# A projection in units of 512 columns, with the contraction as the outer loop

## The chip, the core and the metric

The kernel runs on one NeuronCore of a Trainium2 chip. Its engines run their own instruction queues in order and meet only at semaphores: TensorE (PE in the profile) multiplies, ScalarE (ACT), VectorE (DVE) and GpSimd (POOL) work on elements, SyncE (SP) and ScalarE issue DMAs. The metric is the device time of one execution in microseconds (us), lower is better. It is given as the median of several runs; a profile is one further execution.

## What is computed

An encoder layer on 1536 tokens (a sequence of 1024 and one of 512) of width 1024. Cut to what matters here:

```python
h = rmsnorm(x, norm_pre)
p = h @ w_in                      # (1536, 1024) @ (1024, 9744)
q_m, k_m, v_m, o_m, z_m, if_raw, q_a, k_a, v_a, z_a, g_m, g_a = split(p)
# two branches: an mLSTM in both directions, and grouped-query attention with rotary positions
merged = sigmoid(g_m) * (y_mem @ w_mo) + sigmoid(g_a) * (y_att @ w_ao)
y = rmsnorm(x + merged @ w_out, norm_final)
```

The change touches only the first stage: the norm, the product with `w_in`, and what runs beside it. Every product in it is made of three matmuls, high x high, high x low and low x high: each float32 operand is split into a high part (the value rounded to the fp32r format) and a low part (the rest).

## The kernel before

The kernel is four stages one after the other, with a barrier between them: `project`, `attend`, `mlstm`, `finish`. `project` takes the time up to about 1358 us of the profile.

**What `project` does.** The 12 token tiles of 128 tokens are normalised, transposed on TensorE (eight 128x128 transposes into two banks) and split into `act_hi` (ScalarE's copy, "act high") and `act_lo` (VectorE's subtraction, "act low"), which stay in SBUF. The 9744 columns of `w_in` are taken in 38 units of 256 columns (`WCOL`); unit 0 has 16 gate columns more (272). A unit's weights come as one DMA into `raw`, are split into `w_hi` (VectorE, "high"; GpSimd for unit 0) and `w_lo` (GpSimd, "low"), each with two slots for whole units, eight slices of the contraction each.

**Two kinds of unit.** In a token-major unit (18 of them, unit 0 included) a token tile is the stationary operand and 256 weight columns are moving. In a feature-major unit (20) 128 weight columns are stationary and 512 tokens are moving. Both make six groups ("group") with one accumulator bank of 512 columns each: a token-major group is two token tiles, a feature-major one a row of 128 features by 512 tokens. Inside a group the eight contraction slices follow each other, three matmuls each, into the same bank. ScalarE evacuates a bank when its group is done ("evacuate") and issues a store after three.

**The order** of all work beside it is written by hand in `project_plan`: each step has a tick, each engine's list is sorted by it, and each engine then runs its list in order. A tick is one group, some 5.6 us. Unit 0 is special: tile t is normalised, transposed (at tick t/2 - 0.6) and multiplied (at tick t/2) while it arrives. Beside the units run the gate preparation (four exchanges through DRAM on the SP queue, tick 7 to 20) and from tick 40 on the rotary work for the attention ("load tile" to "store stack"), one token tile each 14 ticks.

```python
        at("pe", tick - 0.6, "transpose", t)      # tick = t / 2
        at("act", tick - 0.55, "act high", t)
        at("dve", tick - 0.5, "act low", t)
        at("pe", tick, "first unit", t)
        at("act", tick + 0.6, "first out", t)
```

Of the kernel before, what the change touches and what calls it, by code (L numbers as in the profile page):

```python
# [11 lines left out]
P = 128  # L12
# [99 lines left out]
WCOL = 256  # L112
NIF = 4 * HM
GROUPS = TT // 2
HALFG = GROUPS // 2
ROPE_AT, ROPE_STEP = 40, 14
# [23 lines left out]
def project_plan():  # L140
# [6 lines left out]
    for t in range(TT):  # L147
        tick = t / 2
        at("sp", tick - (4.5 if t < 3 else 2.9), "load x", t)
        at("act", tick - 2.0, "square", t)  # L150
        at("dve", tick - 1.8, "mean", t)
        at("act", tick - 1.7, "root", t)
        at("dve", tick - 1.5, "norm", t)
# [10 lines left out]
    for u in range(1, len(units)):  # L164
        start = GROUPS * (u - 1)
        at("sp", start - 3.5 if u > 2 else (1.0, 5.3)[u - 1], "load weights", u)
        for k in range(KT):
            at("dve", start + 0.2 + 0.25 * k + (3.0 if u == 1 else 0), "high", u, k)
            at("pool", start + 0.3 + 0.25 * k + (3.0 if u == 1 else 0), "low", u, k)
        for n in range(GROUPS):  # L170
            at("pe", GROUPS * u + n, "group", u, n)
            at("act", GROUPS * u + n + 1.05, "evacuate", u, n)
    for engine, tick, kind in (
            ("dve", 7.2, "gate inputs"), ("pe", 8.1, "gate rows"), ("act", 8.6, "soft"), ("dve", 9.3, "cumulate"),
            ("sp", 9.8, "send totals"), ("sp", 10.4, "fetch totals"), ("dve", 11.1, "offsets"),
            ("sp", 11.6, "send offsets"), ("sp", 12.2, "fetch offsets"), ("dve", 12.9, "maxima"),
            ("sp", 13.5, "send peaks"), ("sp", 14.1, "fetch peaks"), ("dve", 14.8, "peak offsets"),
            ("sp", 15.3, "send peak offsets"), ("sp", 15.9, "fetch peak offsets"), ("dve", 16.6, "stabilise"),
            ("act", 17.2, "gate exponents"), ("sp", 17.5, "store max"), ("pe", 18.1, "gate columns"),
            ("dve", 18.6, "columns out"), ("sp", 19.3, "store columns")):  # L180
        at(engine, tick, kind)
    at("sp", 20.3, "load gains")
    at("pool", 22.0, "swap gains")
    for t in range(TT):
        base = ROPE_AT + ROPE_STEP * t
        for engine, tick, kind in (
                ("sp", 0.0, "load tile"), ("dve", 1.4, "tables"), ("act", 1.3, "rope square"), ("dve", 1.7, "sum squares"),
                ("act", 2.3, "rope root"), ("dve", 2.4, "cosine"), ("pool", 2.3, "sine"), ("dve", 2.7, "invert"),
                ("dve", 3.4, "add"), ("pool", 3.9, "rope normalise"), ("act", 4.8, "rope high"), ("dve", 5.4, "rope low"),
                ("sp", 6.2, "store v")):  # L190
            at(engine, base + tick, kind, t)
        for f in range(RBANKS):
            tick = base + 6.6 + f
# [8 lines left out]
def project(nc, x, w_in, norm_pre, b_if, rope, q_gain, k_gain, p_feat, p_tok, stacks, v_stacks, neg_max, columns, bounce):  # L202

    with Scope(nc, "a") as sc:
# [38 lines left out]
        x_loaded, raw_loaded, gain_loaded = sc.sems("x_loaded", 3), sc.sem("raw_loaded"), sc.sem("gain_loaded")  # L243
# [5 lines left out]
        first_hi, hi_made, lo_made, acc_full = (sc.sem(n) for n in ("first_hi", "hi_made", "lo_made", "acc_full"))  # L249
# [32 lines left out]
        def groups_before(u):  # L282
            return 0 if u == 0 else TT + GROUPS * (u - 1)

        def uses_before(u):
            return 0 if u == 0 else TT // NB + u - 1
# [4 lines left out]
        def half_of(u, n):  # L291
            return (2 * u + n // HALFG) % 2

        nc.all_engine_barrier()
        with nc.Block() as block:

            @block.sync
            def _(sp):
# [5 lines left out]
                for _, _, kind, n in plan["sp"]:  # L304
# [5 lines left out]
                    elif kind == "load weights":  # L310
                        u = n[0]
                        col = units[u][1] if u else C_IF
                        if u:
                            sp.wait_ge(lo_made, CREDIT + KT * u)
                        sp.dma_start(raw[:, :, 0:width(u)], w_cols[:, :, col:col + width(u)]).then_inc(raw_loaded, 16)
# [45 lines left out]
                    elif kind == "load tile":  # L361
# [4 lines left out]
                        else:  # L366
                            for s in range(2):
                                sp.wait_ge(stored[s], CREDIT + 16 * (W_A + 2 * W_KV) // WCOL)
# [20 lines left out]
            def _(pool):  # L389
# [5 lines left out]
                for _, _, kind, n in plan["pool"]:  # L395
                    if kind == "first high":
                        k = n[0]
                        pool.wait_ge(raw_loaded, CREDIT + 16)
# [1561 lines left out]
```

## Time and profile before

| | |
|---|---|
| median of 3 runs | 2586.27 us (2585.47 to 2586.95) |
| the profiled execution | 2584.93 us, of which the span is 2583.1 us |
| TensorE busy | 2427.8 us |
| VectorE, ScalarE, GpSimd busy | 1099.3, 915.0, 834.4 us |
| end of the projection's last evacuation | 1351.3 us |
| first instruction of the next stage's loads | 1358.40 us |

How to read it: a matmul's row has a duration that overlaps its successors (a 512-column matmul shows some 390 ns but the next begins 230 ns later), so spacings between starts, or between evacuations, tell the time, and the busy column does not. L numbers are lines of the kernel.

### The profile page before, as it was taken

The page shows a single profiled execution, that of the slowest core. Times are in us where ns is not written, and L with a number is a line of the kernel's source. Part 1 is how long each engine was busy: PE and PEld are TensorE (multiplying, and loading weights), DVE is VectorE, ACT ScalarE, POOL GpSimd, SP SyncE. Part 2 cuts the span into 40 slices and gives each one's busy share as a digit, 9 for nine tenths or more (in the row PEclk, how much of TensorE's full clock was granted, in tenths as well). Part 3 has the DMA queues.
Part 4 walks back from the last instruction along what each step waited for, and adds up shares of the span by engine and source line. Part 5 has one row for each costly group of instructions (what it writes and reads, how often), then busy time and mean ns, then how long its engine had stood idle before and what let it go on. Part 6 is the DMA issues. An engine that isn't in the chain of part 4 may idle for free. (4 is left out here: it accounts for less than half of the span.)

```text
span 2583.1 us, 37333 instructions
## 1 busy us (share of the span) xinstructions
PE 2427.8 (94%) x14357; PEld 2119.0 (82%) x14357; DVE 1099.3 (43%) x1959; ACT 915.0 (35%) x1708; POOL 834.4 (32%) x724
## 2 busy tenths in 40 slices
PE   6999999999999999999997998989869995999998
PEld 6999998888999998888875777777658884888887
DVE  5211222232322233222106888888768883113322
ACT  5111111111211212212116877777767773211121
POOL 2111222132322233212105777767600002533320
PEclk9999999999999999999998999999989997999999
DMA  4322233333333233332214233231055544743332
GB/s 152 99 77 92 83 112 107 123 110 111 100 104 124 95 112 115 115 116 90 86 49 151 88 105 111 80 100 37 15 167 172 176 130 144 257 167 126 118 139 82
DMA packets 203610, 292.96 MB, mean 113 GB/s; under 512 B 9296, under 2 KB 145328, under 8 KB 203440
## 3 DMA queue, kind: packets, MB, share of 16 engines
q1 hardware_dynamic: 169168, 230.41, 27.8%
q10 hardware_dynamic: 34272, 60.31, 6.3%
q8 instruction: 104, 1.70, 0.3%
q14 instruction: 66, 0.54, 0.1%
HBM read 183.53 MB, written 107.15 MB: 113 GB/s over the span
## 5 line engine op out<-in xcount | busy, mean ns | idle before, releaser
L407 POOL TENSOR_TENSOR a_w_lo<-a_raw,a_w_hi 128x256 fp32r<-128x256 f32 (+1 forms) x304 | 242.0, 825 | 881.8 <-DVE a_w_hi L503 881.2
L727 PE MATMUL a_acc<-a_w_hi,a_act_hi 128*128 128x256 f32 (+1 forms) x1728 | 488.5, 283 | 0.7 <-POOL a_w_lo L407 0.7
L728 PE MATMUL a_acc<-a_w_lo,a_act_hi 128*128 128x256 f32 (+1 forms) x1728 | 487.8, 282 | 0.0
L729 PE MATMUL a_acc<-a_w_hi,a_act_lo 128*128 128x256 f32 (+1 forms) x1728 | 487.6, 282 | 0.0
L678 ACT ACTIVATE a_stage<-a_acc 128x512 f32<-128x512 f32 x222 | 132.7, 598 | 821.8 <-PE a_acc L729 821.7
L728 PE MATMUL a_acc<-a_act_lo,a_w_hi 128*128 128x512 f32 x960 | 381.1, 397 | 0.0
L727 PE MATMUL a_acc<-a_act_hi,a_w_hi 128*128 128x512 f32 x960 | 380.6, 396 | 0.0
L729 PE MATMUL a_acc<-a_act_hi,a_w_lo 128*128 128x512 f32 x960 | 376.8, 392 | 0.0
L1487 POOL TENSOR_TENSOR t_prob<-t_prob,t_rsum 128x1024 f32<-128x1024 f32 (+1 forms) x192 | 308.5, 1610 | 123.2 <-DVE t_rsum L1507 123.2
L727 PEld LDWEIGHTS a_acc<-a_w_hi,a_act_hi 128*128 128x128 f32 x1728 | 327.4, 189 | 1.0 <-POOL a_w_lo L407 1.0
L729 PEld LDWEIGHTS a_acc<-a_w_hi,a_act_lo 128*128 128x128 f32 x1728 | 327.8, 190 | 0.0
L728 PEld LDWEIGHTS a_acc<-a_w_lo,a_act_hi 128*128 128x128 f32 x1728 | 325.3, 188 | 0.0
L503 DVE CAST a_w_hi<-a_raw 128x256 fp32r<-128x256 f32 x296 | 167.2, 624 | 257.9 <-PE a_acc L729 257.6
L1503 DVE TENSOR_REDUCE t_nmax<-t_scr 128x1 f32<-128x1024 f32 (+1 forms) x192 | 199.0, 1036 | 94.6 <-PE t_scr L1566 94.5
L727 PEld LDWEIGHTS a_acc<-a_act_hi,a_w_hi 128*128 128x128 f32 x960 | 181.3, 189 | 42.4
L1513 DVE TENSOR_TENSOR t_pt_lo<-t_flip,t_pt_hi 128x512 fp32r<-128x512 f32 x320 | 206.5, 678 | 18.2 <-issue 10.3
L729 PEld LDWEIGHTS a_acc<-a_act_hi,a_w_lo 128*128 128x128 f32 x960 | 180.3, 188 | 40.6
L728 PEld LDWEIGHTS a_acc<-a_act_lo,a_w_hi 128*128 128x128 f32 x960 | 180.3, 188 | 38.3
L1566 PE MATMUL t_scr<-t_k,t_q 128*128 128x512 f32 x640 | 183.9, 402 | 27.2 <-DMA t_k<-stacks 18.2
L1575 PE MATMUL t_flip<-t_ident,t_prob 128*128 128x128 f32 x1280 | 183.4, 276 | 25.4 <-DVE t_pt_lo L1513 25.1
L1534 ACT ACTIVATE t_prob<-t_scr,t_nmax 128x1024 f32<-128x1024 f32 (+1 forms) x192 | 187.7, 977 | 48.0 <-DVE t_nmax L1503 32.4
L1575 PEld LDWEIGHTS t_flip<-t_ident,t_prob 128*128 128x128 f32 x1280 | 149.2, 141 | 66.5 <-DVE t_pt_lo L1513 32.2
(207 smaller groups left out, 3989.3 us busy)
## 6 DMA issues: line engine op xcount, KB each, us to landing
a_raw<-w_in SPq DMA_DIRECT2D x37, 1024.0 KB, 5.1
p_feat<-a_stage ACTq DMA_DIRECT2D x40, 768.0 KB, 3.5
p_tok<-a_stage ACTq DMA_DIRECT2D x36, 768.0 KB, 3.9
stacks<-a_flat SPq DMA_DIRECT2D x72, 256.0 KB, 2.4
t_q<-stacks SPq DMA_DIRECT2D x8, 1536.0 KB, 6.6
t_k<-stacks SPq DMA_DIRECT2D x16, 768.0 KB, 9.2
m_raw<-p_feat SPq DMA_DIRECT2D x24, 512.0 KB, 4.1
f_stage<-p_feat SPq DMA_DIRECT2D x12, 1024.0 KB, 6.9
```

What stands on the lines that cost most here:

```text
L407: nc.gpsimd.tensor_sub(w_lo[cut], raw[:, k, 0:width(u)], w_hi[cut].bitcast(F32)).then_inc(lo_made, 1)
L503: nc.vector.tensor_copy(w_hi[:, u % 2, k, 0:WCOL], raw[:, k, 0:WCOL]).then_inc(hi_made, 1)
L678: nc.scalar.activation(stage[:, s, g % HALFG, :], acc[g][:], units[u][2]).then_inc(evacuated[g], 1)
L727: nc.tensor.matmul(out, stat_hi, mov_hi, start=first, stop=False)
L728: nc.tensor.matmul(out, stat_hi, mov_lo, start=False, stop=False)
L729: return nc.tensor.matmul(out, stat_lo, mov_hi, start=False, stop=last)
L1487: nc.gpsimd.tensor_mul(prob[n % 3][:, 0:w], prob[n % 3][:, 0:w], rsum[:, 1, n % 4:n % 4 + 1].to_broadcast([P, w])).then_inc(normed, 1)
L1503: nc.vector.tensor_reduce(out=nmax[:, n % 4:n % 4 + 1], in_=scr[n % 2][:, 0:w], axis=AX.X, op=ALU.max, negate=True).then_inc(max_made, 1)
L1513: nc.vector.tensor_sub(pt_lo[b][place(m, i)], flip[x % FLIPS][:], pt_hi[b][place(m, i)].bitcast(F32)).then_inc(lo_made[x % FLIPS], 1)
L1534: nc.scalar.activation(prob[n % 3][:, 0:w], scr[n % 2][:, 0:w], ACT.Exp, bias=nmax[:, n % 4:n % 4 + 1], accum_out=rsum[:, 0, n % 4:n % 4 + ...
L1566: ins = nc.tensor.matmul(scr[n % 2][:, i * CH:(i + 1) * CH], q_t[s][:, hd % 2, q * P:(q + 1) * P], k_t[s][:, part, keys], start=(part == 0 ...
L1575: ins = nc.tensor.transpose(flip[x % FLIPS][:, j, :], prob[n % 3][:, (4 * i + j) * P:(4 * i + j + 1) * P], ident[:])
```

## The change

- Units have 512 columns: 19 instead of 38. Unit 0 (now 16 + 512 columns) is made in two parts per token tile, 272 and 256 columns, each with its own bank; a tile's turn in it lasts one tick instead of half a tick.
- All later units run with the contraction as the outer loop: a unit is two halves, a half is eight steps (`STEP` = 0.75 tick), a step is one contraction slice into all six banks, three matmuls each. The six banks of a half are all complete in its last step.
- `w_hi` and `w_lo` are rings of nine slices of 528 columns. A slice of a coming unit is made when the one nine before it has been used in the second half of its unit (`slice_free`), or the unit is done (`acc_full`).
- Weights come as pairs of slices, four DMAs a unit, into `raw` with room for two pairs. The high copies of unit 0 move from GpSimd to ScalarE.
- Stores are by quarters of the tokens, or by 128 features, from two stage buffers of three banks' width.
- Ticks of the gate work move to 13 to 25, those of the rotary work to one token tile each 12 ticks from tick 48.

```diff
-WCOL = 256
+WCOL = 512
+HALFW = WCOL // 2
+HALFT = TT // 2
+SPAN = 12
+STEP = SPAN / 2 / KT
+SLICES = 9
+ROPE_AT = 4 * SPAN
...
-        tick = t / 2
-        at("sp", tick - (4.5 if t < 3 else 2.9), "load x", t)
...
-        at("pe", tick - 0.6, "transpose", t)
-        at("act", tick - 0.55, "act high", t)
-        at("dve", tick - 0.5, "act low", t)
-        at("pe", tick, "first unit", t)
-        at("act", tick + 0.6, "first out", t)
-    units = projection_units()
-    at("sp", -4.45, "load weights", 0)
+        at("sp", t - (8.0 if t < 3 else 3.9), "load x", t)
+        at("act", t - 2.9, "square", t)
+        at("dve", t - 2.7, "mean", t)
+        at("act", t - 2.6, "root", t)
+        at("dve", t - 2.5, "norm", t)
+        at("pe", t - 0.6, "transpose", t)
+        at("act", t - 0.55, "act high", t)
+        at("dve", t - 0.5, "act low", t)
+        at("pe", t, "first unit", t)
+        at("act", t + 1.1, "first out", t)
     for k in range(KT):
-        at("pool", -2.0 + 0.1 * k, "first high", k)
-        at("pool", -1.95 + 0.1 * k, "low", 0, k)
...
+        if k % 2 == 0:
+            at("sp", (-7.9, -6.9, -2.8, -2.7)[k // 2], "load weights", 0, k)
+        at("act", (-3.0, -3.0, -2.2, -2.2, -1.7, -1.7, -1.6, -1.6)[k] + 0.01 * k, "first high", k)
+        at("pool", -2.5 + 0.1 * k, "low", 0, k)
+    for u in range(1, len(projection_units())):
+        start = SPAN * u
         for k in range(KT):
...
+            ready = start - (5.9 if u > 1 else 0.0) + STEP * k if k else start - 6.2
+            if k % 2 == 0:
+                at("sp", ready - (2.2 if u > 1 or k else 2.0), "load weights", u, k)
+            at("dve", ready, "high", u, k)
+            at("pool", ready + 0.1, "low", u, k)
+            for half in range(2):
+                at("pe", start + SPAN / 2 * half + STEP * k, "step", u, half, k)
+        for half in range(2):
+            for b in range(NB):
+                at("act", start + SPAN / 2 * (half + 1) - STEP + STEP / NB * (b + 1) + 0.1, "evacuate", u, half, b)
...
-        w_hi = sc.sb("w_hi", [P, 2, KT, NIF + WCOL], F32R)
-        w_lo = sc.sb("w_lo", [P, 2, KT, NIF + WCOL], F32R)
-        raw = sc.sb("raw", [P, KT, NIF + WCOL])
-        stage = sc.sb("stage", [P, 2, HALFG, CH])
+        w_hi = sc.sb("w_hi", [P, SLICES, NIF + WCOL], F32R)
+        w_lo = sc.sb("w_lo", [P, SLICES, NIF + WCOL], F32R)
+        raw = sc.sb("raw", [P, 2, 2, NIF + WCOL])
+        stage = sc.sb("stage", [P, 2, NCH, CH])
...
+        def await_slice(eng, u, k):
+
+            was = KT * u + k - SLICES
+            if was >= 0:
+                v, j = was // KT, was % KT
+                if v == 0 or j == KT - 1:
+                    eng.wait_ge(acc_full, CREDIT + groups_before(v + 1))
+                else:
+                    eng.wait_ge(slice_free, CREDIT + (KT - 1) * (v - 1) + j + 1)
...
+                        pair = (KT * u + k) // 2
+                        if pair >= 2:
+                            sp.wait_ge(lo_made, CREDIT + 2 * (pair - 1))
...
                     elif kind == "first unit":
                         t = n[0]
-                        if t >= NB:
-                            pe.wait_ge(evacuated[t % NB], CREDIT + 1)
                         s = slice(t * P, (t + 1) * P)
...
+                        for part, cut in enumerate((slice(0, NIF + HALFW), slice(NIF + HALFW, NIF + WCOL))):
+                            b = (2 * t + part) % NB
+                            if t >= NB // 2:
+                                pe.wait_ge(evacuated[b], CREDIT + 2 * t // NB)
                             for k in range(KT):
...
+                                if part == 0 and k % 4 == 0:
+                                    pe.wait_ge(act_lo_made[k // 4], CREDIT + t + 1)
...
+                    elif kind == "step":
+                        u, half, k = n
+                        i = ring(u, k)
+                        if half == 0:
+                            pe.wait_ge(lo_made, CREDIT + KT * u + k + 1)
+                        for b in range(NB):
+                            if k == 0:
+                                pe.wait_ge(evacuated[b], CREDIT + uses_before(u, half))
+                            if units[u][0]:
+                                s = slice((HALFT * half + b) * P, (HALFT * half + b + 1) * P)
+                                last = three(acc[b][:], act_hi[:, k, s], act_lo[:, k, s],
+                                             w_hi[:, i, 0:WCOL], w_lo[:, i, 0:WCOL], k == 0, k == KT - 1)
```

## Rows read from the trace of the kernel before

**Rows 1.** The page, busy time of the engines.
```profile
PE 2427.8 (94%) x14357; PEld 2119.0 (82%) x14357; DVE 1099.3 (43%) x1959; ACT 915.0 (35%) x1708; POOL 834.4 (32%) x724
```

**Rows 2.** Windows: length, busy PE, PEld, DVE, ACT, POOL, granted clock, DMA share, GB/s.
```profile
0.00:72.00 72.00, 51.07 (x389) 50.51 (x390) 35.56 (x70) 34.74 (x86) 19.11 (x35) 1.00 0.45 151
...
1250.64:1284.00 33.36, 33.36 (x145) 27.07 (x144) 4.99 (x8) 3.60 (x6) 5.91 (x8) 1.00 0.22 80
```

**Rows 3.** All waits of TensorE from 0 to 1352: total, times, longest us.
```profile
PE a_flip L741 <- DVE a_flat L489: 16.8, 1, 16.8
PE a_flip L741 <- DVE a_act_lo L496: 3.4, 1, 3.4
PE a_acc L727 <- POOL a_w_lo L407: 0.7, 1, 0.7
```

**Rows 4.** Timeline of ScalarE (start, duration): one unit of each kind.
```profile
174.42 0.60 ACT L678 ACTIVATE a_stage<-a_acc 128x512 f32<-128x512 f32 x1 [5.08 <-PE a_acc L729]
...
208.50 0.60 ACT L678 ACTIVATE a_stage<-a_acc 128x512 f32<-128x512 f32 x1 [5.08 <-PE a_acc L729]
...
1250.64 0.60 ACT L678 ACTIVATE a_stage<-a_acc 128x512 f32<-128x512 f32 x1 [4.96 <-PE a_acc L729]
...
1284.00 0.60 ACT L678 ACTIVATE a_stage<-a_acc 128x512 f32<-128x512 f32 x1 [4.96 <-PE a_acc L729]
```

**Rows 5.** Timeline of VectorE in the last stage: first and last of eight evacuations.
```profile
2200.26 0.69 DVE L1836 TENSOR_TENSOR f_stage<-f_stage,f_acc 128x512 f32<-128x512 f32 x1 [4.23 <-PE f_acc L108]
...
2238.34 0.69 DVE L1836 TENSOR_TENSOR f_stage<-f_stage,f_acc 128x512 f32<-128x512 f32 x1 [4.75 <-PE f_acc L108]
```

**Rows 6.** Timeline of TensorE at the start; transposes are L741.
```profile
22.13 1.94 PE L741 MATMUL a_flip<-a_ident,a_flat 128*128 128x128 f32 x8 [3.37 <-DVE a_act_lo L496]
23.72 0.57 PE L727 MATMUL a_acc<-a_w_hi,a_act_hi 128*128 128x272 f32 x1
...
24.32 0.43 PE L729 MATMUL a_acc<-a_w_hi,a_act_lo 128*128 128x272 f32 x1
...
27.04 0.43 PE L729 MATMUL a_acc<-a_w_hi,a_act_lo 128*128 128x272 f32 x1
...
28.99 0.39 PE L727 MATMUL a_acc<-a_w_hi,a_act_hi 128*128 128x272 f32 x1 [0.74 <-POOL a_w_lo L407]
...
29.47 1.03 PE L741 MATMUL a_flip<-a_ident,a_turn 128*128 128x128 f32 x8
...
33.37 1.04 PE L741 MATMUL a_flip<-a_ident,a_flat 128*128 128x128 f32 x8
34.16 0.37 PE L727 MATMUL a_acc<-a_w_hi,a_act_hi 128*128 128x272 f32 x1
```

**Rows 7.** The same stretch on ScalarE ("act high") and VectorE ("act low").
```profile
34.01 1.09 ACT L659 ACTIVATE a_act_hi<-a_flip 128x512 fp32r<-128x512 f32 x2 [0.29 <-PE a_flip L741]
...
21.29 1.29 DVE L496 TENSOR_TENSOR a_act_lo<-a_flip,a_act_hi 128x512 fp32r<-128x512 f32 x2 [0.76 <-ACT a_act_hi L659]
...
34.63 1.29 DVE L496 TENSOR_TENSOR a_act_lo<-a_flip,a_act_hi 128x512 fp32r<-128x512 f32 x2 [1.15 <-ACT a_act_hi L659]
```

**Rows 8.** ScalarE's squares of tiles 0, 1; x loads before 60; GpSimd in the last stage.
```profile
12.48 1.06 ACT L650 ACTIVATE a_flat<-a_st 128x1024 f32<-128x1024 f32 x1 [2.80 <-DMA a_st<-x]
...
17.38 1.06 ACT L650 ACTIVATE a_flat<-a_st 128x1024 f32<-128x1024 f32 x1 [2.24 <-DMA a_st<-x]
...
a_st<-x SPq DMA_DIRECT2D x12, 512.0 KB, 3.7
...
2191.48 5.03 POOL L1790 TENSOR_TENSOR f_w_lo<-f_raw,f_w_hi 128x512 fp32r<-128x512 f32 x4 [5.78 <-ACT f_w_hi L1806]
```

**Rows 9.** Timeline from the end of the projection to the next stage.
```profile
1351.42 0.34 ACTq L640 DMA_DIRECT2D p_feat<-a_stage  x1
...
1358.40 0.37 SPq L1454 DMA_DIRECT2D t_q<-stacks  x1
```

**Rows 10.** Timeline of VectorE: ends of "cumulate" and of "stabilise".
```profile
93.32 0.42 DVE L523 TENSOR_TENSOR_SCAN a_cum<-a_ones,a_log_f 64x128 f32<-64x128 f32 x1
...
125.69 0.35 DVE L562 SCALAR_TENSOR_TENSOR a_edge<-a_m_loc,a_peak,a_edge 128x128 f32<-128x128 f32 x1
```

More of the change, by code:

```diff
@@ L173, in project_plan @@
-    for engine, tick, kind in (
[L174 to L180, printed above, removed]
+        at("sp", t - (8.0 if t < 3 else 3.9), "load x", t)
@@ new lines, in project_plan @@
+    for engine, tick, kind in (
+            ("dve", 13.2, "gate inputs"), ("pe", 14.1, "gate rows"), ("act", 14.6, "soft"), ("dve", 15.3, "cumulate"),
+            ("sp", 15.8, "send totals"), ("sp", 16.4, "fetch totals"), ("dve", 17.1, "offsets"),
+            ("sp", 17.6, "send offsets"), ("sp", 18.2, "fetch offsets"), ("dve", 18.9, "maxima"),
+            ("sp", 19.5, "send peaks"), ("sp", 20.1, "fetch peaks"), ("dve", 20.8, "peak offsets"),
+            ("sp", 21.3, "send peak offsets"), ("sp", 21.9, "fetch peak offsets"), ("dve", 22.6, "stabilise"),
+            ("act", 23.2, "gate exponents"), ("sp", 23.5, "store max"), ("pe", 24.1, "gate columns"),
+            ("dve", 24.6, "columns out"), ("sp", 25.3, "store columns")):
@@ L181, in project_plan @@
         at(engine, tick, kind)
-    at("sp", 20.3, "load gains")
-    at("pool", 22.0, "swap gains")
+    at("sp", 26.3, "load gains")
+    at("pool", 28.0, "swap gains")
     for t in range(TT):
-        base = ROPE_AT + ROPE_STEP * t
+        base = ROPE_AT + SPAN * t
         for engine, tick, kind in (
[L187 to L190, printed above, removed]
+                ("sp", 0.3, "load tile"), ("dve", 1.5, "tables"), ("act", 1.6, "rope square"), ("dve", 2.0, "sum squares"),
+                ("act", 2.4, "rope root"), ("dve", 2.5, "cosine"), ("pool", 2.5, "sine"), ("dve", 2.9, "invert"),
+                ("dve", 3.6, "add"), ("pool", 4.0, "rope normalise"), ("act", 4.7, "rope high"), ("dve", 5.4, "rope low"),
+                ("sp", 6.3, "store v")):
@@ L660, in _ @@
                                 .then_inc(act_hi_made[half], 1)
+                    elif kind == "first high":
+                        k = n[0]
+                        act.wait_ge(raw_loaded[k // 2 % 2], CREDIT + raw_count(0, k))
+                        nc.scalar.activation(w_hi[:, k, :], raw_of(0, k), ACT.Copy).then_inc(first_hi, 1)
                     elif kind == "first out":
                         t = n[0]
-                        b, half = t % NB, t // GROUPS
-                        act.wait_ge(acc_full, CREDIT + t + 1)
@@ L665, in _ @@
-                        nc.scalar.activation(gate_tok[:, t, :], acc[b][:, 0:NIF], ACT.Copy).then_inc(gates_taken, 1)
-                        nc.scalar.activation(stage[:, half, t % GROUPS // 2, t % 2 * WCOL:(t % 2 + 1) * WCOL],
-                                             acc[b][:, NIF:NIF + WCOL], ACT.Copy).then_inc(evacuated[b], 1)
-                        if t % GROUPS == GROUPS - 1:
+                        s, place = t // NCH % 2, t % NCH
+                        if place == 0 and t >= 2 * NCH:
+                            act.wait_ge(stored[s], CREDIT + 16)
@@ L677, in _ @@
-                        act.wait_ge(acc_full, CREDIT + groups_before(u) + g + 1)
-                        nc.scalar.activation(stage[:, s, g % HALFG, :], acc[g][:], units[u][2]).then_inc(evacuated[g], 1)
-                        if g % HALFG == HALFG - 1:
-                            for i in range(g - HALFG + 1, g + 1):
-                                act.wait_ge(evacuated[i], CREDIT + uses_before(u) + 1)
-                            send_half(u, g)
+                        u, half, b = n
+                        s = b // NCH
@@ new lines, in _ @@
+                        if b % NCH == 0:
+                            act.wait_ge(stored[s], CREDIT + 16 * (2 * u + half))
+                        act.wait_ge(acc_full, CREDIT + groups_before(u) + NB * half + b + 1)
+                        nc.scalar.activation(stage[:, s, b % NCH, :], acc[b][:], units[u][2]).then_inc(evacuated[b], 1)
+                        if b % NCH == NCH - 1:
+                            for i in range(b - NCH + 1, b + 1):
+                                act.wait_ge(evacuated[i], CREDIT + uses_before(u, half) + 1)
+                            send(u, 2 * half + s)
```

136 lines of the change are left out of this document (55 added, 81 removed).

## Prediction

> **What bounds the kernel now.** I read the page first: TensorE is busy for 94% of the span [rows 1]. Then the windows of the projection: TensorE is busy throughout at a granted clock of 1.00, while VectorE and ScalarE each need 3.6 to 5.0 us of a 33.4 us unit [rows 2]. Last the waits: in the whole projection TensorE waited three times, 16.8, 3.4 and 0.7 us, all before 30 us [rows 3]. So the projection is a plain sum of matmul spacings, and the change can only pay by shorter spacings or cost by new waits. The spacing is read from evacuations, since a matmul row's own duration overlaps the next one.
>
> A token-major unit of 256 columns takes 34.08 us for 288 matmuls, 0.1183 us each; a feature-major unit takes 33.36 us for 144 matmuls of 512 columns, 0.2317 us each [rows 4]. Both are steady over the seventeen and twenty units of their kind.
>
> **Part 1: wider matmuls.** Sixteen of the seventeen later token units become eight of 512 columns; the seventeenth joins the first unit as its second part, still at 256. That removes 4608 matmuls of 256 columns and adds 2304 of 512: 16 x 34.08 = 545.3 us become 2304 x 0.2317 = 533.8 us, so -11.5 us. Feature units keep their 2880 matmuls of 512, merely regrouped, at nothing. The trace shows no token-major matmul of 512 columns in this stage. Bounds: in the last stage, with other tile sizes, seven evacuations at 24 matmuls each take 38.08 us, 0.2267 us a matmul [rows 5]; twice the 256-column spacing would be 0.2367. That is -23.0 us to 0. I take 0.2317: same stage, same activation tiles, weight rows that again are an odd multiple of 64 bytes (1088, then 2112).
>
> The Trainium skill, "TensorE: Matmul & The Clock Gate", section "Back-to-back issue gap", gives columns/2.4 ns plus 2.5 ns, that is 109.2 and 215.8 ns for 256 and 512 columns. The trace has 118.3 and 231.7; by the page's rule the gain would be 2.5 ns on each of 2304, or 5.8 us instead of 11.5.
>
> **Part 2: order inside the first unit.** This is where I expect the gain to be lost. Before, a token tile's turn lasts half a tick and its transposes stand 0.6 tick ahead, so the queue reads transposes of t+1, then matmuls of t. The turn now lasts a full tick but the transposes still stand only 0.6 ahead: the queue reads matmuls of t, transposes of t+1, matmuls of t+1. TensorE must then wait for its own transposes to pass through ScalarE and VectorE. In the rows: transposes start at 33.37, ScalarE's copy at 34.01 (+0.64), VectorE's subtraction at 34.63 (+0.62) [rows 6, 7]; a matmul that waited for such a subtraction started 0.84 after its start (21.29 to 22.13) [rows 6, 7]. Sum 2.10 us. Without a wait the matmuls follow the transposes by 0.79 (33.37 to 34.16). So 1.31 us idle per tile, for tiles 1 to 11: +14.4 us. Bounds: nothing if something else hid it, but behind the transposes TensorE's queue holds only the waiting matmuls; 1.5 us each, +16.5, if the second half of the tile also arrives late. It does not: its subtraction ends 0.6 later, under the first twelve matmuls (1.5 us). ScalarE and VectorE are free in time: the turn lasts about 8 us (2.10 + 3.11 for 24 matmuls of 272, which is 29.47 to 33.37 less 0.79 [rows 6], + 2.84 for 24 of 256), their work per tile about 4.
>
> **Part 3: the start.** Weights now come in pairs of slices into a buffer of two pairs; pair 2 (slices 4 and 5) is issued when slices 0 and 1 are split, pair 3 when 2 and 3 are. All eight high copies move from GpSimd to ScalarE, and ScalarE's queue holds high copies 6 and 7 and the square and root of x tile 2 ahead of the high copy of activation tile 0. Step by step, from rows 8 unless said: x tile 0 is there at 12.5; 1600 KB more are there at 17.4, so the first weight pair (544 KB) at about 14.2. Two high copies at 0.60 [rows 4]: 15.4. Square to root of tile 0, as before some 2.7 with its table load: 18.1. High copies 2 and 3: 19.2; lows 2 and 3 at 1.26 each: 21.3. Pair 3 issued there and landed after 3.7 to 5: about 25.5. High copies 6 and 7, square and root of tile 2: 28.4. High copy of activation tile 0 (0.62) and its subtraction (0.84): first matmul at about 30.0, against 23.72 before [rows 6]. The first 24 matmuls took 5.75 then (23.72 to 29.47) with 0.74 of waiting for weights, now 5.0: 35.0. So 5.5 us later, and the transposes of tile 1 (0.79 and some 0.08 of re-entry) are still to come: +6.4 us. At the start the spacing is 0.227 (24.32 to 27.04, twelve matmuls) instead of 0.13 [rows 6], which may last some matmuls longer. Bounds by that and by the landing of the two pairs: +4 to +9.
>
> **Part 4: entry of unit 1.** The ring has one free slice, so slice 0 of unit 1 is ready early, and slices 1 to 7 can be made only once the first unit is done. TensorE spends 18 x 0.2317 = 4.17 us on slice 0. VectorE's high copy of 512 columns is some 0.6 to 1.2, GpSimd's low 1.26 to 1.5 [rows 8]: ready after 1.9 to 2.8. Cost 0, cover 1.4 us; without it, up to 2 us once. Later slices need 2 to 3 us of work per 4.17 us step and are made eight steps before use: 33 us of cover, over a 4 to 5 us load. Here the SP queue matters: the loads of unit 2 stand between the gate exchanges, which last 32.4 us from VectorE's 93.32 to 125.69 [rows 10]. In the new queue VectorE's "maxima" stands behind the high copy of slice 1 of unit 2, which waits for the first step of unit 1's second half, nine steps or 37.5 us into the unit, and "stabilise" behind that of slice 6, fourteen steps or 58.4 us in. From there: high copy 0.8, stabilise 1.5, table load and two exponentials 1.9, so the gate exponents are done 62.6 us in; ScalarE's evacuations behind them are due from 63.3 on (fifteen steps and 0.7) and wanted 3.5 later. Cost 0, up to +4 once.
>
> **Part 5: evacuation in bursts.** Six banks now fill within one step, 0.695 us apart, and bank 0 is wanted again 3.47 us after it is full. ScalarE needs 0.60 per bank [rows 4], about 0.4 to issue a store after three, and 1.28 for a table load: bank 0 is free after about 2.1, bank 3 after 4.5 (wanted after 5.6), bank 5 after 5.7 (wanted after 6.9). Cost 0, cover 1.1 us; before, a bank had some 27 us. Rope's steps on ScalarE end well before (a chain of about 23 us, started 0.2 tick into the unit, against 5.475 ticks of 5.56). If the cover were short by 0.5 us at each of 36 half-unit ends: +18.
>
> **Part 6: the end.** The last evacuation's store was issued at 1351.42 and the next stage began at 1358.40 [rows 9]. Now the store before it is issued only some 2 us earlier and shares the DMA engines: +0.5 us (0 to 2). Semaphores (two more), the renamed ticks and the doubled packet size lie beside all this: 0.
>
> **Sum.** -11.5 + 14.4 + 6.4 + 0.5 = +9.8 us. The profiled execution took 2584.93 us (span 2583.1), giving 2594.7; the median is 1.34 above it, so I predict 2596.1 us. A measurement here tells about 0.2% (5.2 us) from no change.
>
> **Rivals.**
> *Spacing depends on layout, and gains more* (the other sign). The last stage's 0.2267 [rows 5] shows that 512 columns can be faster. If only the token units reach it: -23.0, total -1.7, 2584.6. If feature units do too, another 2880 x 0.005 = -14.4: 2570.2. It decides (faster by over 5.2) from a mean spacing of 0.2288 over all 5184. Against: the rows' stride mod 128 bytes stays what it was. 16%, half of it faster.
> *No gain by width*: spacing 0.2367; total +21.3, 2607.6. 8%.
> *Bursts stall*: +18, 2614. For: cover fell from 27 us to about 1; against: the sum above. 6%.
> *Ring or gate chain late once*: +4, 2600 (to 2604). 8%.
> *The first unit's chain is hidden after all*: +9.8 - 14.4, 2581.7. 4%.
> *Clock*: idle gaps let it fall. The Trainium skill, the same page, section "A second HAM failure mode: psum-queue depth-cycling", tells of a kernel whose cycling through banks idled TensorE often enough for that. The trace has low-clock matmuls only after idle stretches of many us [rows 3, 6]; each of the 48 matmuls of a tile's turn at the low clock would cost about 0.1 us, so one turn 4.8 and 2601 for one. 2%.
> *Forecast* (spacing near 0.2317, chain exposed, late start): 56%, 2589 to 2603.
>
> Slower by over 0.2%: 8 + 6 + 8 + 2 and nearly all of the 56, 0.74. Within: half of the first rival, the hidden chain in part, the forecast's lower edge, 0.17. Faster: 0.09. The range 2583 to 2607 leaves out the far layout case and the bursts; its ends are near the layout's 2584.6 and the width's 2607.6.
>
> **What the new profile should show.** TensorE's waits: eleven of about 1.3 us, released by VectorE's subtraction (line of "act low"), and none with the evacuations as releaser. First projection matmul near 30 us; first unit over near 126 us, where the old kernel had finished units 0 and 1 at 105.9. Token units of 66.7 us (evacuation to evacuation), feature units the same. A token unit of 65.3 means the layout rival, 68.2 no gain by width. Waits of L727-like matmuls on the ScalarE evacuation mean the bursts; on GpSimd, the ring. Most likely to be wrong: the 5 ns per matmul, since each ns is 2.3 us, and the landing times at the start.

## The result, and the profile after

The changed kernel took 2600.19 us (median of five runs, 2595.14 to 2602.99) against 2586.27 (2585.47 to 2586.95): a ratio of 1.0048 over all runs, with a 95% interval of 1.0037 to 1.0059 (the two medians alone give 1.0054). It is slower by half a per cent. The prediction was 2596.1, range 2583 to 2607. The profiled execution took 2600.64 us with a span of 2598.8, 15.7 more than before.

First the page of the new kernel, then all waits of TensorE in the projection (total, times, longest us).

```profile
PE 2423.3 (93%) x12053; PEld 2010.2 (77%) x12053; DVE 990.4 (38%) x1807; ACT 909.9 (35%) x1718; POOL 795.6 (31%) x564
```

```profile
PE a_flip L769 <- DVE a_flat L510: 20.2, 1, 20.2
PE a_acc L755 <- DVE a_act_lo L517: 19.8, 12, 8.3
PE a_acc L755 <- POOL a_w_lo L428: 2.8, 1, 2.8
```

Against [rows 3]: the wait on VectorE's subtraction came once before and now comes twelve times, once at the start (8.3 us) and eleven times in the first unit, 1.05 us each. The wait on GpSimd's low part lasts 2.8 us and stands in unit 1; the old kernel's one of 0.7 stood in its first unit. No evacuation holds TensorE up.

The next rows are one turn of the first unit, from the new kernel's timeline (start, duration). They answer to [rows 6, 7].

```profile
30.45 0.56 PE L755 MATMUL a_acc<-a_w_hi,a_act_hi 128*128 128x272 f32 x1 [8.28 <-DVE a_act_lo L517]
...
39.12 1.03 PE L769 MATMUL a_flip<-a_ident,a_flat 128*128 128x128 f32 x8
39.75 1.08 ACT L677 ACTIVATE a_act_hi<-a_flip 128x512 fp32r<-128x512 f32 x2 [7.17 <-PE a_flip L769]
40.38 1.29 DVE L517 TENSOR_TENSOR a_act_lo<-a_flip,a_act_hi 128x512 fp32r<-128x512 f32 x2 [8.03 <-ACT a_act_hi L677]
...
41.12 0.39 PE L755 MATMUL a_acc<-a_w_hi,a_act_hi 128*128 128x272 f32 x1 [0.97 <-DVE a_act_lo L517]
...
47.07 1.04 PE L769 MATMUL a_flip<-a_ident,a_turn 128*128 128x128 f32 x8
...
63.04 1.03 PE L769 MATMUL a_flip<-a_ident,a_flat 128*128 128x128 f32 x8
```

From transposes to matmul takes 2.00 us (39.12 to 41.12), and a turn some 8.0 (three turns from 39.12 to 63.04 are 23.92). The first matmul of unit 1 starts at 127.17, where the old kernel began its unit 2, the same amount of work, at 105.75: 21.4 us behind.

Then unit 1. These are VectorE, GpSimd and TensorE around the 2.8 us wait, and two windows (length, busy PE, PEld, DVE, ACT, POOL, granted clock, DMA share, GB/s).

```profile
144.97 0.76 DVE L523 CAST a_w_hi<-a_raw 128x512 fp32r<-128x512 f32 x2
157.01 0.15 DVE L479 TENSOR_TENSOR_SCAN a_before<-a_ones,a_totals 4x7 f32<-4x7 f32 x1 [11.28 <-issue]
...
157.63 0.76 DVE L523 CAST a_w_hi<-a_raw 128x512 fp32r<-128x512 f32 x2
...
158.14 2.62 POOL L428 TENSOR_TENSOR a_w_lo<-a_raw,a_w_hi 128x512 fp32r<-128x512 f32 x2 [10.01 <-DVE a_w_hi L523]
...
159.57 0.79 PE L755 MATMUL a_acc<-a_w_hi,a_act_hi 128*128 128x512 f32 x1 [2.78 <-POOL a_w_lo L428]
160.16 0.63 PE L756 MATMUL a_acc<-a_w_lo,a_act_hi 128*128 128x512 f32 x1
160.59 0.63 PE L757 MATMUL a_acc<-a_w_hi,a_act_lo 128*128 128x512 f32 x1
```

```profile
160.00:165.00 5.00, 5.00 (x17) 3.94 (x17) 0.00 (x0) 2.16 (x4) 0.76 (x1) 0.71 0.38 105
165.00:170.00 5.00, 5.00 (x24) 4.03 (x23) 0.22 (x1) 2.48 (x4) 0.00 (x0) 1.00 0.83 318
```

VectorE stood idle for 11.3 us in its step "offsets" until sums came back from DRAM. The high copy of slice 7 of unit 1 was the next entry of its queue, so the slice was ready at 159.5, and TensorE had waited for it since 156.8. Behind that wait the matmuls started 0.43 us apart instead of 0.23: the granted clock was at 1.2 GHz instead of 2.4 for 3.4 us (17 matmuls in a window that holds 24). The first half of unit 1 took 38.17 us instead of 33.4.

The steady units, read from ScalarE's evacuations. The first three rows are token-major half units, the last two feature-major; they answer to [rows 4].

```profile
229.27 1.92 ACT L706 ACTIVATE a_stage<-a_acc 128x512 f32<-128x512 f32 x3 [29.68 <-PE a_acc L757]
...
262.70 1.92 ACT L706 ACTIVATE a_stage<-a_acc 128x512 f32<-128x512 f32 x3 [29.36 <-PE a_acc L757]
...
296.11 1.92 ACT L706 ACTIVATE a_stage<-a_acc 128x512 f32<-128x512 f32 x3 [29.35 <-PE a_acc L757]
...
1260.84 1.92 ACT L706 ACTIVATE a_stage<-a_acc 128x512 f32<-128x512 f32 x3 [29.16 <-PE a_acc L757]
...
1294.05 1.92 ACT L706 ACTIVATE a_stage<-a_acc 128x512 f32<-128x512 f32 x3 [28.89 <-PE a_acc L757]
```

A token half takes 33.42 us, 0.2321 us a matmul, so 66.84 for what were two units of 34.08. A feature half takes 33.21, 0.2306 a matmul, where 33.36 stood before. The end answers to [rows 9]: 6.91 us from the last store to the next stage, 6.98 before.

```profile
1364.66 0.34 ACTq L658 DMA_DIRECT2D p_feat<-a_stage  x1
1371.57 0.37 SPq L1485 DMA_DIRECT2D t_q<-stacks  x1
```

The next stage begins 13.2 us later (1358.40 to 1371.57), and this adds up: +21.4 by the end of the first unit, +4.8 in unit 1 (38.17 against 33.4), -10.6 for eight token units (8 x (68.16 - 66.84)), -2.9 for twenty feature halves (20 x 0.145) make +12.7; the other 0.5 is in small steps. The remaining 2.5 of 15.7 lie behind the projection, in stages that the change doesn't touch. There the clock falls where TensorE waits for a new batch, and it fell for longer: from the start of the next stage on TensorE was at 1.2 GHz for 98.3 us in the old kernel's profile and for 114.5 in the new one's. The same place of the attention stage, the kernel before first, then the new one:

```profile
1610.00:1615.00 5.00, 1.59 (x9) 1.37 (x9) 1.10 (x2) 1.27 (x3) 0.00 (x0) 0.96 1.01 416
1615.00:1620.00 5.00, 4.87 (x19) 3.52 (x18) 4.49 (x9) 3.50 (x6) 2.94 (x2) 0.70 0.16 60
```

```profile
1625.00:1630.00 5.00, 1.69 (x4) 1.38 (x5) 1.34 (x2) 1.26 (x3) 0.00 (x0) 0.72 1.01 412
1630.00:1635.00 5.00, 5.00 (x19) 4.00 (x18) 3.57 (x7) 3.00 (x6) 2.93 (x2) 0.60 0.11 43
```

### The profile page after: what moved, and what is told of

The parts are those of the page before. It is cut to its first block and busy times, and to the rows that moved or that the text cites. A ratio compares the mean times of both kernels' runs of the same rounds, so it can differ in the third digit from the quotient of the medians.

```text
span 2598.8 us, 32306 instructions
## 1 busy us (share of the span) xinstructions
PE 2423.3 (93%) x12053; PEld 2010.2 (77%) x12053; DVE 990.4 (38%) x1807; ACT 909.9 (35%) x1718; POOL 795.6 (31%) x564
## 5 line engine op out<-in xcount | busy, mean ns | idle before, releaser
L428 POOL TENSOR_TENSOR a_w_lo<-a_raw,a_w_hi 128x512 fp32r<-128x512 f32 (+1 forms) x152 | 198.9, 1310 | 890.9 <-DVE a_w_hi L523 882.2
L755 PE MATMUL a_acc<-a_w_hi,a_act_hi 128*128 128x512 f32 (+1 forms) x960 | 363.2, 378 | 22.6 <-DVE a_act_lo L517 19.8
L523 DVE CAST a_w_hi<-a_raw 128x512 fp32r<-128x512 f32 x144 | 61.1, 426 | 798.4 <-PE a_acc L757 787.5
L756 PE MATMUL a_acc<-a_w_lo,a_act_hi 128*128 128x512 f32 (+1 forms) x960 | 358.7, 374 | 0.0
L757 PE MATMUL a_acc<-a_w_hi,a_act_lo 128*128 128x512 f32 (+1 forms) x960 | 358.7, 374 | 0.0
L706 ACT ACTIVATE a_stage<-a_acc 128x512 f32<-128x512 f32 x216 | 119.8, 599 | 520.4 <-PE a_acc L757 516.7
L755 PEld LDWEIGHTS a_acc<-a_w_hi,a_act_hi 128*128 128x128 f32 x960 | 182.0, 190 | 58.4 <-POOL a_w_lo L428 11.9
L757 PEld LDWEIGHTS a_acc<-a_w_hi,a_act_lo 128*128 128x128 f32 x960 | 182.1, 190 | 34.2
L756 PEld LDWEIGHTS a_acc<-a_w_lo,a_act_hi 128*128 128x128 f32 x960 | 182.3, 190 | 32.4
```

The costliest lines, as they stand in the source:

```text
L428: nc.gpsimd.tensor_sub(w_lo[cut], raw_of(u, k), w_hi[cut].bitcast(F32)).then_inc(lo_made, 1)
L755: nc.tensor.matmul(out, stat_hi, mov_hi, start=first, stop=False)
L756: nc.tensor.matmul(out, stat_hi, mov_lo, start=False, stop=False)
L757: return nc.tensor.matmul(out, stat_lo, mov_hi, start=False, stop=last)
```

## The experiments

Each time is a median; the ratio is to the old kernel on the same chip, over all runs, with its 95% interval. "Next stage" is the start of the stage after the projection in the profile: 1358.40 before, 1371.57 after.

### One cause at a time

**ahead** moves the transposes and their two splits half a turn forward.

```diff
-        at("pe", t - 0.6, "transpose", t)
-        at("act", t - 0.55, "act high", t)
-        at("dve", t - 0.5, "act low", t)
+        at("pe", t - 1.1, "transpose", t)
+        at("act", t - 1.05, "act high", t)
+        at("dve", t - 1.0, "act low", t)
```

> The new kernel with the transposes of each activation tile, their high copy and their subtraction half a turn earlier in the three queues, so that TensorE's queue reads transposes of t+1, matmuls of t. Theory (the exposed chain is what the first unit costs): the eleven waits of about 1.05 us by the subtraction go, TensorE waits about 11.5 us less in the first unit, and the time falls from 2600.2 to about 2588.7. Rival (another limit, ScalarE's two evacuations per tile or the square and root of later tiles, lies right behind the chain): the same eleven waits carry another releaser and the time falls by less than 3 us, to 2597 or more.

2581.51 us, ratio 0.9981 (0.9972 to 0.9990); next stage 1352.72, 18.9 us earlier. That is more than expected. Waits of TensorE in the projection of this run, and two of its turns:

```profile
PE a_flip L769 <- DVE a_flat L510: 20.2, 1, 20.2
PE a_flip L769 <- DVE a_act_lo L517: 6.8, 1, 6.8
PE a_acc L755 <- POOL a_w_lo L428: 2.2, 1, 2.2
```

```profile
37.46 1.04 PE L769 MATMUL a_flip<-a_ident,a_turn 128*128 128x128 f32 x8
44.17 1.03 PE L769 MATMUL a_flip<-a_ident,a_flat 128*128 128x128 f32 x8
50.88 1.03 PE L769 MATMUL a_flip<-a_ident,a_flat 128*128 128x128 f32 x8
```

The eleven waits are gone and a turn takes 6.71 us instead of 8.0: 1.3 a turn, although the trace put only 1.05 down as a wait. The difference is in how the trace counts: it counts idle time from the end of the transposes' row, 1.04 us long, but a matmul that waits for nothing starts 0.79 us after the row's start (33.37 to 34.16 in [rows 6]). These 0.25 us are lost too, and stand in no wait. The first turn gained 3.0: tile 1's transposes ran under the start's wait, and the slow spacing of the first matmuls, 0.227 us, ended after nine instead of 27, so that the first 24 took 4.1 us instead of 5.6. In all the first unit ended 16.7 us earlier, at 110.43. Another 2.1 came from unit 1, where a stall of 2.2 us remained and the clock did not fall.

**ring** moves one step of VectorE's queue behind the high copy of slice 7.

```diff
-            ("sp", 15.8, "send totals"), ("sp", 16.4, "fetch totals"), ("dve", 17.1, "offsets"),
+            ("sp", 15.8, "send totals"), ("sp", 16.4, "fetch totals"), ("dve", 17.3, "offsets"),
```

> The new kernel with one number changed: VectorE's step offsets, which waits for sums that come back from DRAM, stands behind the high copy of slice 7 of unit 1 instead of ahead of it. Theory (queue order, not work, stalls unit 1, and the stall also drops the clock for 3.4 us at 159.7): TensorE's wait of 2.8 us on GpSimd's low part goes and with it the clock dip, worth 1.7 us, so 4.5 us less: 2595.7. Rival A (the dip has another cause): only the 2.8 go, 2597.4, and the granted clock still falls in unit 1. Rival B (the slice's load or GpSimd was late itself): the wait stays, 2600.

2595.45 us, ratio 1.0039 (1.0025 to 1.0053). The theory held: the wait on GpSimd is gone, the clock stayed at 1.00 in unit 1, and its first half took 33.61 us instead of 38.17. The next stage began at 1366.15, 5.4 earlier; 0.9 of it had been gained by the end of the first unit, where nothing was changed.

**start** puts tile 0's split ahead of what waits for the last weight pair.

```diff
-        at("act", t - 0.55, "act high", t)
-        at("dve", t - 0.5, "act low", t)
+        at("act", t - 0.55 if t else -1.57, "act high", t)
+        at("dve", t - 0.5 if t else -1.52, "act low", t)
```

> The new kernel with the high copy and the subtraction of activation tile 0 ahead of high copies 6 and 7 and of the square and root of x tile 2 in ScalarE's queue, and ahead of the normalisation of tile 1 in VectorE's. Theory (the late start is a matter of what stands ahead of that copy, which waits for the last weight pair): first matmul at about 24.7 instead of 30.45 us, at most 0.7 us of waiting for slices 6 and 7, so about 5 to 5.7 us less, 2594.5 to 2595.2. Rival (the weights themselves are the limit): the first matmul starts early but the eighteenth waits for slices 6 and 7 until about 30, and less than 3 us is won.

2592.10 us, ratio 1.0017 (1.0008 to 1.0026), 8.1 less than the new kernel, where at most 5.7 were expected.

```profile
24.50 0.56 PE L755 MATMUL a_acc<-a_w_hi,a_act_hi 128*128 128x272 f32 x1 [2.28 <-DVE a_act_lo L517]
29.84 0.40 PE L755 MATMUL a_acc<-a_w_hi,a_act_hi 128*128 128x272 f32 x1 [0.60 <-POOL a_w_lo L428]
```

First matmul at 24.50 instead of 30.45, 0.60 us of waiting for the late slices: the 5.9 us were queue order. The next stage began at 1363.43, 8.1 earlier, as this run had a stall of 2.1 us in unit 1 without a fall of the clock.

**own** puts the new order into the old kernel.

```diff
-        at("pe", tick - 0.6, "transpose", t)
-        at("act", tick - 0.55, "act high", t)
-        at("dve", tick - 0.5, "act low", t)
+        at("pe", tick - 0.1, "transpose", t)
+        at("act", tick - 0.05, "act high", t)
+        at("dve", tick - 0.02, "act low", t)
```

> The kernel before with its transposes 0.1 tick ahead of the matmuls of their own tile instead of 0.6, high copy and subtraction with them: the queue order of the first unit that the change brought, in the old kernel. Theory: eleven waits of 1.05 to 1.31 us appear on VectorE's subtraction and the time rises by 11.5 to 14.4 us, to 2597.8 to 2600.7. Rival (the waits in the new kernel come from its two banks per tile, not from the order): within 2 us of 2586.3.

2628.21 us, ratio 1.0166 (1.0150 to 1.0181): 41.7 more than the old kernel, three times what I expected. TensorE's waits up to 110 us in this run, and one turn:

```profile
PE a_acc L727 <- DVE a_act_lo L496: 33.1, 12, 5.4
```

```profile
45.18 1.03 PE L741 MATMUL a_flip<-a_ident,a_flat 128*128 128x128 f32 x8
46.31 1.06 ACT L650 ACTIVATE a_flat<-a_st 128x1024 f32<-128x1024 f32 x1 [4.55 <-PE a_flip L741]
...
47.43 0.38 ACT L666 ACTIVATE a_stage<-a_acc 128x256 f32<-128x256 f32 x1
...
47.70 0.20 ACT L654 ACTIVATE a_stat<-a_stat 128x1 f32<-128x1 f32 x1
47.79 0.60 ACT L659 ACTIVATE a_act_hi<-a_flip 128x512 fp32r<-128x512 f32 x1
```

The direction is right, but in most turns the move did more than expose a chain. A later tile's square reuses the buffer that these transposes read, so it now waits for them too, and it stands ahead of the high copy with an evacuation and a root. The high copy starts 2.6 us after the transposes instead of 0.64 [rows 6, 7], eight of the eleven waits behind the first are 2.9 to 3.7 us long, and the clock was at half for 3.4 us four times in this unit. All of the profiled loss is there (next stage 1395.60, +37.2). Tiles 9 to 11 have no later tile's square ahead of their high copy, and there the run does measure the chain alone:

```profile
93.11 1.04 PE L741 MATMUL a_flip<-a_ident,a_flat 128*128 128x128 f32 x8
98.30 1.04 PE L741 MATMUL a_flip<-a_ident,a_flat 128*128 128x128 f32 x8
```

Their high copies start 0.63 us after the transposes, their waits are 1.07, 1.07 and 1.06 us, as in the new kernel, and a turn takes 5.19 us where the old order takes 3.90 (29.47 to 33.37 in [rows 6]): 1.3 us a turn. So the new kernel's two banks per tile are not what makes its waits.

**again** is the new kernel once more.

> The new kernel itself, once more. Its five times lay at 2595 and at 2600 to 2603, and its profile showed the clock at half for 3.4 us in unit 1, behind the 2.8 us stall. Theory (the fall of the clock behind that stall comes in some executions only): times of either group again, and a profile with a stall of 2.8 us in unit 1 with or without the fall; without it the first half of unit 1 takes 36.4 us instead of 38.17.

2598.89 us (2597.16 to 2600.26), ratio 1.0044 (1.0028 to 1.0059). The stall was 2.6 us, and the clock fell behind it again (38.02 us for the half). Behind stalls of 2.8 and 2.6 us it fell, behind 2.2, 2.1 and 1.9 (ahead, start, narrow) it did not. That it comes in some executions only is not borne out, though two profiles cannot exclude it. Nor is it a rule for waits elsewhere: of the eight waits of 2.9 to 3.7 us in the first unit of the run own, four had a fall beside them and four had none.

### Together

**best** has the edits of ring and start, and splits the first unit's turn, so that the next tile's transposes stand between its two parts (cut to the entries of the queue; the loop over the parts in the step itself goes with it).

```diff
-        at("pe", t, "first unit", t)
+        for part in range(2):
+            at("pe", t + 0.5 * part, "first unit", t, part)
```

> The new kernel with the three faults of its order mended together: the first unit's two parts are two entries of TensorE's queue with the next tile's transposes between them, so that the second part's 24 matmuls (2.84 us) cover the chain of 2.10; the high copy of tile 0 as in the run start; offsets as in the run ring. Theory: the first unit ended at 121.4 in the run start, less eleven exposed chains of 1.31 gives 107.0; from there as in the run ring, whose projection took 1231.7 us from that point, so it ends at 1338.7 where the kernel before ended at 1350.3: 11.6 us faster than before, about 2574.9. Rival (the gains overlap, since the first unit's end sets when VectorE and the loads reach unit 1): a new wait in unit 1 on GpSimd's low part of 2 us or more, and 2577 or more.

2573.79 us, ratio 0.9949 (0.9935 to 0.9963). The first unit ended at 106.97 and the next stage began at 1346.82, 11.6 us before the old kernel's, as worked out. All waits of TensorE in its projection:

```profile
PE a_flip L770 <- DVE a_flat L511: 20.2, 1, 20.2
PE a_acc L756 <- DVE a_act_lo L518: 2.3, 1, 2.3
PE a_acc L756 <- POOL a_w_lo L429: 0.2, 1, 0.2
```

### Width, and where the weights lie

**narrow** issues each token-major product as two matmuls into the halves of its bank.

```diff
-                                last = three(acc[b][:], act_hi[:, k, s], act_lo[:, k, s],
-                                             w_hi[:, i, 0:WCOL], w_lo[:, i, 0:WCOL], k == 0, k == KT - 1)
+                                for c in (slice(0, HALFW), slice(HALFW, WCOL)):
+                                    last = three(acc[b][:, c], act_hi[:, k, s], act_lo[:, k, s],
+                                                 w_hi[:, i, c], w_lo[:, i, c],
+                                                 k == 0 and c.start == 0, k == KT - 1 and c.start > 0)
```

> The new kernel, all else alike, with each token-major matmul of 512 columns issued as two of 256 into the two halves of its bank. It separates width from loop order. Theory (the change's gain comes from width): each pair takes 2 x 0.1183 instead of 0.2320, so a token unit goes from 66.8 to 68.1 us and the eight of them cost 10.7 us more: 2610.9. Rival (it comes from the loop order and from the addresses that follow each other): token units stay below 67.3 us, and the time rises by less than 4 us.

2607.75 us, ratio 1.0075 (1.0060 to 1.0090). Two of its token half units:

```profile
228.66 1.96 ACT L706 ACTIVATE a_stage<-a_acc 128x512 f32<-128x512 f32 x3 [30.38 <-PE a_acc L757]
...
262.66 1.96 ACT L706 ACTIVATE a_stage<-a_acc 128x512 f32<-128x512 f32 x3 [29.90 <-PE a_acc L757]
```

A token unit takes 68.0 us, 0.1181 a matmul of 256. With the new order and the old width the old spacing is back, so width is what gained. The next stage began 7.5 us later, less than the 10.7 expected: eight units at +1.2 are some 9.3, less 0.9 for a shorter stall (1.9), 1.5 for the fall of the clock that did not occur and 0.3 because the first unit ended earlier. The other 0.9 lies mostly in the halves that have transposes of other work in them.

**row544, row576, shift64, shift128** are the run best with other places for the weights' high and low rows (the lines of `w_hi`; those of `w_lo` are alike).

```diff
-        w_hi = sc.sb("w_hi", [P, SLICES, NIF + WCOL], F32R)
+        w_hi = sc.sb("w_hi", [P, SLICES, 576], F32R)                              # row576; row544: 544
+        w_hi = sc.sb("w_hi", [P, SLICES, 576], F32R)[:, :, 16:16 + NIF + WCOL]    # shift64; shift128: 32
```

> The run best with 16 more columns of unused room in each row of the weights' high and low ring, so that slices stand 2176 bytes apart (17 times 128) instead of 2112 (33 times 64). Nothing else changes. Theory (the spacing in this stage is set by where the operands lie: in the last stage, where weight slices are 2048 bytes apart, it is 0.2267): the spacing falls from 0.2320 and 0.2307 towards 0.2267, a token unit takes 65.3 us instead of 66.8 and a feature unit 65.3 instead of 66.4, and up to 24 us are won over the run best. Rival (the last stage is faster for another reason, such as fewer writers beside TensorE): less than 0.5 ns a matmul, within 3 us of the run best.

> The run best with 48 more unused columns in each ring row: slices 2304 bytes apart (9 times 256). If the distance as such matters by a power of two above 128 bytes, it is faster than the row of 2176 bytes; if 128 is what matters, both are alike; if the distance does not matter, both equal the run best.

> The run row576 with the slices beginning 64 bytes into their rows: distances between slices, and between high and low part, stay multiples of 256, the place relative to the activation tiles moves by 64. Theory A (only the distances among the weights matter): half units stay at 32.64 us. Theory B (the place relative to the activation operand or to a boundary matters): they go back towards 33.2 to 33.4, some 20 us more than row576 in all.

> As shift64, with the slices 128 bytes into their rows. Under theory B it tells the unit: if 128 is enough the half units stay at 32.64, if it takes 256 they go up. Theory A: 32.64 us.

**old320** is the kernel before with only its weight rows at 320 columns instead of 272.

> The kernel before with nothing but 48 unused columns in each row of its high and low weights: 1280 bytes apart (5 times 256) instead of 1088. Theory (the distance between weight slices sets the spacing whatever the loop order): its feature units fall from 33.36 to 32.64 us (144 x 0.2267), which over twenty is 14.4 us, and its token units of 256 columns fall too, by up to 288 x 0.005 = 1.4 us each, together 14 to 38 us less than 2586.3. Rival (it needs the new loop order): feature units stay at 33.36.

```text
run       bytes between  start in   token     feature   next     median   ratio (95%)
          weight rows    row        half, us  half, us  stage
best      2112           0          33.43     33.21     1346.82  2573.79  0.9949 (0.9935-0.9963)
row544    2176           0          33.39     33.49     1349.29  2576.62  0.9955 (0.9942-0.9969)
row576    2304           0          32.64     32.64     1323.98  2552.87  0.9862 (0.9847-0.9877)
shift64   2304           64         32.96     33.60     1347.36  2576.57  0.9959 (0.9944-0.9974)
shift128  2304           128        33.46     33.45     1353.52  2582.37  0.9983 (0.9973-0.9992)
before    1088           0          34.08     33.36     1358.40  2586.27
old320    1280           0          34.56     32.64     1353.03  2580.35  0.9974 (0.9963-0.9984)
```

Halves are 144 matmuls of 512 columns (in the last two rows, token units of 288 of 256). The run row576, two token halves and two feature halves:

```profile
234.80 1.90 ACT L707 ACTIVATE a_stage<-a_acc 128x512 f32<-128x512 f32 x3 [28.59 <-PE a_acc L758]
...
267.44 1.90 ACT L707 ACTIVATE a_stage<-a_acc 128x512 f32<-128x512 f32 x3 [28.59 <-PE a_acc L758]
...
1247.60 1.90 ACT L707 ACTIVATE a_stage<-a_acc 128x512 f32<-128x512 f32 x3 [28.34 <-PE a_acc L758]
...
1280.24 1.90 ACT L707 ACTIVATE a_stage<-a_acc 128x512 f32<-128x512 f32 x3 [28.62 <-PE a_acc L758]
```

32.64 us for 144 matmuls is 0.2267, the spacing of the last stage [rows 5], now for both kinds: the place of the operands sets this part of the spacing. Distances between rows alone do not: shift64 and shift128 keep them and lose 23 and 30 us of projection. Of the two theories of those runs, A fell and B stands, though not by its figures: it gave 33.2 to 33.4, and shift64 has 32.96 and 33.60. The padding also changes the distance between the high and the low ring, and no run separates that from the distance of the rows. Feature units of the old kernel gain the same 0.72 us by such a row (old320), so the loop order isn't needed. But its token units of 256 columns lose 0.48, 0.1200 a matmul instead of 0.1183, where a gain was expected: 5.7 us less in all, not 14 to 38.

## Why the prediction was right, point by point

- **Sum and sign.** Predicted +9.8, measured +13.9 on the medians. The forecast case came true, with a rival on top of it. That it came so near is in part luck: the profile has +4.8 in unit 1, +2.5 behind the projection and -2.9 in the feature units, none of which was in the sum.
- **Part 1, width, -11.5.** Measured -10.6: spacing 0.2321 against 0.2317. The run narrow shows that width made it. The 5.8 us that the prediction works out from the Trainium skill, "TensorE: Matmul & The Clock Gate", section "Back-to-back issue gap", did not come. That section calls its formula the gap of an isolated matmul and gives other figures for a stream, which the prediction leaves out. Feature units, which I put at nothing, gained 2.9. They run the same matmuls in another order, and from weight rows that lie elsewhere; which of the two made it was not tested, but row544 and row576 show that places alone move these halves by more (33.21 to 33.49 and 32.64).
- **Part 2, order inside the first unit, +14.4.** Right in mechanism and size: 2.00 us for tile 1, 2.10 for tile 4 (63.04 to 65.14) against 2.10 from transposes to matmul, and 1.3 us a turn by the run ahead, and by the last turns of the run own, against 1.31. The trace's waits alone (1.05) would have made it 11.5.
- **Part 3, the start, +6.4.** First matmul at 30.45, predicted 30.0, and the run start shows the cause. The whole first unit came out at +21.4 against 14.4 + 6.4 = 20.8. The slow spacing of 0.227 at the start lasted through the first 27 matmuls, until 36.6, where the old kernel had 16; so the first 24 took 5.6 us (30.45 to 36.02), not 5.0.
- **Part 4, entry of unit 1 and gate chain, 0.** This step failed. I followed "maxima" and "stabilise" through VectorE's queue in unit 2's highs and gave them +4 once, at 8%. The gate exponents were in time, done at 194.0, the evacuations due from 195.5. What was late was unit 1's own slice 7, one step earlier in the same queue: it stood behind "offsets", which waits for a trip through DRAM. My "33 us of cover" counted eight steps, which slices of unit 1 cannot have (slice 7 is wanted 29 us after it could first be made), and did not ask what stood ahead of it. Without the stall the half took 4.6 us less (ring). The wait itself is 2.8 of that. The runs ahead and start had a stall and no fall of the clock, and took 0.3 us more than ring's half and their wait together; so 0.3 is the stall's further cost, and 1.5 is left for the clock. The +4 had about the right size and the wrong place.
- **Part 5, bursts, 0.** Right: no wait on an evacuation.
- **Part 6, the end, +0.5.** Measured -0.1.
- **The clock rival (2%).** Its price was for gaps inside a tile's turn, and there the clock did not fall: eleven gaps of 1.05 us left it at 1.00. It fell once, behind the stall of unit 1.
- **Not in the sum:** 2.5 us behind the projection. In the fourteen profiles of this case the time from the next stage's start to the end of the span is 1224.4 to 1230.0 us, though the instructions are the same. Time at half clock goes with it in the main: 98.3 us of it at 1224.7 (before), 114.5 at 1227.3 (after), 124.1 at 1230.0 (row576), but 108.9 at 1228.5 (narrow) and 109.0 at 1225.2 (ahead). So it is not shown that the clock makes all of the 2.5. What decides how long it stays down there is open. The new kernel's own two times at 2595 had a mean granted clock of 0.979, the three at 2600 to 2603 one of 0.977.
- **The layout rival (16%).** Its mechanism is real and its prices were right: "65.3" for a token unit is what row576 has (2 x 32.64). That it stayed out is no proof of my reason, an odd multiple of 64 bytes before and after: row544 has a multiple of 128 bytes and gains nothing either, and shift64 and shift128 lose the gain at a row distance that gave it. I was right there by luck.

So the change does what it says, and lost it again around the edges: 13.5 us gained in the steady units, 21.4 lost in the first, 4.8 in unit 1. With its order mended it is 0.5% faster than the old kernel, with the padded rows 1.4%. At rows of that kind width is worth more: 2 x 34.56 (old320) becomes 65.28 (row576), 3.8 us a token unit instead of 1.3.

## What to carry to other kernels

When a turn is made longer, every lead that is written in turns must be checked again as a queue: what now stands between the producer and its consumer, and what each entry ahead of it waits for. A step that waits for a trip through DRAM belongs behind whatever the bound engine wants during that trip. Before matmul counts are tuned, try the place of the operands: 48 unused columns a row took 20.9 us off the run best, more than the mended change itself gained, and 5.7 off the old kernel. Try it by measuring: 16 columns gained nothing, and moving all rows by 64 bytes undid it.

## What the hardware showed that I had not expected

- The spacing of 512-column matmuls hangs on where the weights lie, 0.2267 us at best and up to 0.233 (33.60 for 144). Rows 2304 bytes apart gave the best and rows 2176 or 2112 apart did not, and moving all of them by 64 or 128 bytes lost it. Matmuls of 256 columns went the other way, 0.1183 to 0.1200. Which operand's place matters, and to what, is open.
- Idle time that the trace calls a wait understates a stall of TensorE: 1.05 us of wait cost 1.3 a turn, since the row before it ends 0.25 us after the point where an unhindered matmul would have started.
- A single stall of 2.6 to 2.8 us in unit 1, where TensorE was else busy, was followed by 3.4 us at half clock, shorter ones were not (2.2, 2.1, 1.9; five profiles in all). In the run own only four of eight waits of 2.9 to 3.7 us had a fall beside them, so length alone does not decide it.
